# Pieces of the next head's projections placed whole behind one attention unit instead of dealt out matmul by matmul

## The edit

One condition of `fill_plan` is changed. `steps[i][1]` is the number of the next matmul within its piece, so it is zero only at the start of a piece. A unit's share now goes on past its goal until the piece that is begun is finished. Which matmuls there are, their order among themselves, the banks and the copies stay the same; the copy of a piece still stands behind the unit whose share holds its last matmul.

```diff
             for j, n in enumerate(mine):
                 goal = total * (j + 1) / len(mine)
                 plan[n] = []
-                while i < len(steps) and (done < goal or j == len(mine) - 1):
+                while i < len(steps) and (done < goal or steps[i][1] or j == len(mine) - 1):
                     plan[n].append(steps[i][:2])
                     done += steps[i][2]
                     i += 1
```

## What the kernel has to compute

```python
# D_MODEL 2048, BATCH 4, SEQ 2048, HEAD_DIM 128, 16 heads (8 of kind A, 8 of kind B), D_FF 5632
h = h + 0.5 * swiglu(rms_norm(h, g_ffn1[i]), w_ffn1_gu[i], w_ffn1_down[i])
u = rms_norm(h, g_mix[i])
z = u @ w_in[i]
qa, ka, va, qb, kb, vb, fl = jnp.split(z, SPLIT_POINTS, axis=-1)
# A: 64-frame chunks, each sees itself and 8 chunks to the left, plus a learned bias by distance
o_a = chunked_relpos_attention(hd(qa, 8), hd(ka, 8), hd(va, 8), rel_bias[i])
# B: causal; the logit gets F[t] - F[s], F = cumsum(log_sigmoid(fl + b_forget))
o_b = forgetting_attention(hd(qb, 8), hd(kb, 8), hd(vb, 8), fl + b_forget[i])
h = h + jnp.concatenate([o_a, o_b], axis=-1) @ w_out[i]
h = h + 0.5 * swiglu(rms_norm(h, g_ffn2[i]), w_ffn2_gu[i], w_ffn2_down[i])
h = h + sigmoid(rms_norm(h, g_ple[i]) @ w_ple_gate[i]) * (p[i] @ w_ple_proj[i])
out = rms_norm(h, g_final)
```

## Baseline

| | us |
|---|---|
| time, median of 3 runs | 3409.41 |
| the profiled execution's own time | 3410.0 |
| its span, core 7 (late), the slowest | 3408.9 |
| spans of the four late cores | 3403.7 to 3408.9 |
| spans of the four early cores | 3259.9 to 3269.2 |
| core 7: TensorE busy | 3295.3 (97%) |
| core 7: VectorE busy | 1087.1 (32%) |
| core 7: ScalarE busy | 560.3 (16%) |
| core 7: share of the chain that ended last, TensorE | 92% |

### One profiled run, no edit

How to read it: one execution, slowest core, us unless ns; L and a number is a source line. 1 busy time by engine, 2 the same in 40 slices (tenths; PEclk the granted TensorE clock), 3 DMA queues, 4 the chain that set the end, 5 groups by cost and what they waited for, 6 DMA issues and landing times.

```text
span 3408.9 us, 51295 instructions; the slowest of 8 cores (3259.9 to 3408.9 us)
## 1 busy us (share of the span) xinstructions
PE 3295.3 (97%) x19909; PEld 1767.9 (52%) x19909; DVE 1087.1 (32%) x1946; ACT 560.3 (16%) x1034; POOL 273.6 (8%) x521
## 2 busy tenths in 40 slices
PE   4999999999999999999999989999999999999997
PEld 1444444444456444444444446776655666666654
DVE  4312121212265312120212173346644222122175
ACT  3000000000123000000000032346631000000042
POOL 0000000000000000000000000000001110011110
PEclk9999999999999999999999999999999999999998
DMA  6544444444365444444545434444448565566674
GB/s 158 88 79 78 78 75 79 72 80 78 65 161 133 85 76 80 75 75 75 78 78 80 75 65 84 74 89 85 82 81 152 98 104 104 101 99 105 98 138 123
DMA packets 109683, 313.66 MB, mean 92 GB/s; under 512 B 18240, under 2 KB 31488, under 8 KB 109312
## 3 DMA queue, kind: packets, MB, share of 16 engines
q0 software_dynamic: 74560, 270.70, 47.5%
q1 hardware_dynamic: 34880, 39.60, 4.0%
HBM read 569.36 MB, written 11.57 MB: 170 GB/s over the span
## 4 chain that ended last, share of the span: by engine, by line
PE 92%; DVE 3%; DMA 2%; issue 1%; ACT 1%; SPq 0%; DVEq 0%; POOL 0%; ACTq 0%; POOLq 0%
PE bank L431 49%; PE bank L454 23%; PE bank L546 6%; PE bank L538 4%; PE bank L661 2%; PE bank L494 2%; PE bank L686 2%; PE bank L484 1%; DMA H_l<-xT 1%; PE bank L587 1%; PE bank L563 1%; DMA W_l<-wg 1%; DVE t1acc_l L929 1%; DVE H_l L987 1%; PE bank L407 0%
## 5 line engine op out<-in xcount | busy, mean ns | idle before, releaser
L454 PE MATMUL bank<-A_l,W_l 128*128 128x512 bf16 (+1 forms) x4224 | 844.1, 361 | 6.7 <-DVE H_l L987 6.2
L454 PEld LDWEIGHTS bank<-A_l,W_l 128*128 128x128 bf16 x4224 | 411.3, 98 | 437.1 <-issue 19.7
L431 PE MATMUL bank<-X_l,W_l 128*128 128x512 bf16 x2816 | 618.4, 382 | 3.7 <-DVE X_l L941 2.5
L431 PE MATMUL bank<-SX_l,W_l 128*128 128x512 bf16 x2816 | 608.8, 379 | 0.0
L987 DVE SCALAR_TENSOR_TENSOR H_l<-bank,H_l 128x512 f32<-128x512 f32 (+1 forms) x576 | 372.3, 647 | 407.8 <-PE bank L454 405.0
L967 DVE TENSOR_TENSOR A_l<-bank,t1silu_l 128x512 bf16<-128x512 f32 x176 | 121.7, 692 | 1071.6 <-PE bank L431 1071.6
L431 PE MATMUL bank<-Y_l,W_l 128*128 128x384 bf16 x2816 | 459.1, 326 | 0.4 <-DVE Y_l L941 0.4
L431 PEld LDWEIGHTS bank<-X_l,W_l 128*128 128x128 bf16 x2816 | 276.6, 98 | 346.6 <-issue 18.8
L431 PEld LDWEIGHTS bank<-SX_l,W_l 128*128 128x128 bf16 x2816 | 275.5, 98 | 332.0
L431 PEld LDWEIGHTS bank<-Y_l,W_l 128*128 128x128 bf16 x2816 | 275.4, 98 | 183.2 <-issue 1.5
L764 ACT ACTIVATE t1silu_l<-bank 128x512 f32<-128x512 f32 x176 | 105.1, 597 | 1580.7 <-PE bank L431 1580.7
(11 more groups left out here) (104 smaller groups left out, 1595.2 us busy)
## 6 DMA issues: line engine op xcount, KB each, us to landing
W_l<-gu POOLq DMA_DIRECT2D x264, 512.0 KB, 5.4
W_l<-dn POOLq DMA_DIRECT2D x132, 512.0 KB, 5.4
W_l<-wi POOLq DMA_DIRECT2D x62, 512.0 KB, 5.5
H_l<-xT SPq DMA_DIRECT2D x16, 1024.0 KB, 16.7
W_l<-wg POOLq DMA_DIRECT2D x26, 576.0 KB, 5.9
W_l<-wo POOLq DMA_DIRECT2D x26, 512.0 KB, 7.1
out<-H_l SPq DMA_DIRECT2D x8, 768.0 KB, 3.7
B_l<-s_fr SPq DMA_DIRECT2D x8, 384.0 KB, 8.5
```

The source lines that it names most:

```text
L431: ins = nc.tensor.matmul(bank[b0 + half][:, 0:w], lhsT=wt[:, c * 128:(c + 1) * 128], rhs=XN[ph][:, c, a:a + w], start=c == 0, stop=c == 15)
L454: ins = nc.tensor.matmul(bk[:, 0:w], lhsT=wt[:, col:col + 128], rhs=f["a"][:, jl, a:a + w], start=jl == 0, stop=jl == nj - 1)
```

## Expected

It took TensorE on the late core that ends last as the bound. To the time before it added 60 us for heads 8 to 14, 11 for heads 0 to 7 and 5 for copies and outputs: 3485 us, range 3455 to 3512.

## On the chip

New time over old: 1.0252, so slower.

The change made the kernel slower: 3496.53 us (median) against 3410.73 us before, a ratio of 1.0252 with a 95% interval of 1.0229 to 1.0275, or 86 us. The late cores end last as before (spans 3491.5 to 3494.3 us; before 3403.7 to 3408.9), and the early ones grew more, from 3259.9–3269.2 to 3373.2–3378.5 us, without reaching the end.

A forecast was written before the change was run, and what follows sets the result against it.

The forecast's parts named there:

- The main cause: Late cores' attention: chain scores, VectorE, ScalarE, values, about 1.9 us, left uncovered in bare runs; 9.5 us lost a head.
- Where the bare runs lie: Heads 8 to 14: six pieces leave bare runs of 5, 4, 5, 4, 5 and 6 units.
- a run of two is free: Behind a piece two units are ready at once; the third waits until 1.9 us after the piece.
- What a run costs: Bare runs of 3, 4, 5, 6 units take 2.1, 2.7, 3.3, 4.1 us, losing 1.1, 1.3, 1.6, 2.1.
- The run of six: Bare run of six units: sixth waits again; 4.1 us against 2.0 of TensorE's own work, a loss of 2.1.
- the copies and outputs: Drained copies on VectorE and outputs at group ends may add 5 us.
- the 65 us: Bare runs in heads 8 to 14, 60 us, with 5 us for drained copies and outputs at group ends.
- the 11 us: Heads 0 to 7: one run of 3 each in heads 0 to 6, three in head 7; adds 11 us.
- The clock, forecast at nothing: TensorE's clock in the attention: stayed full where TensorE idled in head 15, so nothing was added.

The follow-up runs named there:

- the dealt kernel: Kernel before the change, matmuls dealt out singly, with look-ahead of three units instead of two on the late cores: ratio 0.9969 to before, profiled run 3400.18 us.

## Looking back

### Why the prediction was right

The forecast was 3485 us and slower by over 2%; 3496.5 us was measured, inside the range of 3455 to 3512.

**The main cause.** The loss is TensorE's wait for exponentials in stretches that have no projections left to fill them. Each attention unit hands its scores to VectorE and ScalarE and gets the exponentials back about 1.9 us later; TensorE has only 0.33 us of work of its own in a unit. Dealt out evenly, 0.65 us of projections stood behind each unit and covered the chain. Whole, a piece of 2.6 to 3.6 us stands behind one unit and nothing behind the next three to five: the four to six units from one piece to the next are a bare run. During the piece ScalarE runs out of work (idle 3.8 us in one), after it TensorE does: its waits for exponentials on core 7 grew from 11.5 to 72.8 us. With that wait alone taken away, by values that read a constant tile in place of the exponentials, the kernel with whole pieces took 3423.2 us instead of 3496.5 (3410.7 before the change); the dips of the clock, about 4 us, went with it.

**Where the bare runs lie, and that a run of two is free.** The forecast took pieces behind units 0, 5, 9, 14, 18 and 23 of a head of 29, and a loss only from the third unit of a bare run on, since scores run two units ahead and two are ready. The timeline after shows just that (behind a piece two units go at once and the third stands 1.33 us), and with halves of pieces (runs of two and three) two units passed without a wait, the third waited 0.97 us, and the kernel took about 3450 us.

**What a run costs.** The forecast for runs of 4, 5 and 6 units was 2.7, 3.3 and 4.1 us. In one stretch of six pieces of the trace, from the first scores behind a piece to the next piece, the runs of 4 took 2.69 and 2.74 us, those of 5 took 3.59, 3.40 and 3.51 us, and that of 6 took 5.03 us. All six make 21.0 us against 19.4 forecast. The run of six, behind a piece of values, is the term that was most too small, by 0.9 us. About 0.4 of that lies ahead of its third unit: VectorE copied the piece out first (0.69 us), so that unit came 2.34 us after the piece and not 1.9. The rest is its second wait. The scores of the sixth unit could start only behind the third unit's wait (2406.87 us on core 3), its values came 2.23 us later, and it stood idle for 1.33 us again; the forecast had given the sixth unit 0.8 us over a run of five. A run of five behind the other piece of values had the same copy, its third unit came 2.33 us after the piece, and it still took only 3.51 us. The three runs of five together were too small by 0.6 us. For the copies and outputs the forecast had 5 us in all.

**The sum by heads.** Forecast were 60 us for heads 8 to 14 (29 units each), 5 for copies and outputs, and 11 for heads 0 to 7 (14 units each). Core 7 was 14.9 us late at the end of head 7 and 73.2 us more at the end of head 14. Of the 14.9 us, 2.8 are work done early (at that point a first piece of 3.45 us is done whole, where 0.65 us of it stood before), so heads 0 to 7 lost 12.1 us and heads 8 to 14 lost 76.0. Undisturbed by the clock, one of the latter took 40.2 to 40.5 us against 29.95: some 10.4 us a head, 73 in all. So the mis-sized term is the 65 us, by 8, and the run of six makes most of it (0.9 us in each of seven heads); the 11 us were right within a microsecond or so.

**The clock, forecast at nothing.** That step missed: nothing was added for it, because the clock had stayed full on core 7 where TensorE idled in head 15. On core 7 the granted clock had been 1.00 in every window from 2060 us to the end of the attention, but on core 1, in the same execution of the kernel before, head 15 has a dip. Its windows show busy us of PE, PEld, DVE, ACT and POOL, then the clock, the DMA share and GB/s:

```profile
2490.00:2500.00 10.00, 6.61 (x57) 3.52 (x58) 7.41 (x17) 7.52 (x15) 0.00 (x0) 0.99 0.27 48
2500.00:2510.00 10.00, 7.49 (x56) 4.00 (x55) 5.77 (x12) 7.25 (x14) 0.00 (x0) 0.84 0.01 1
```

After the change core 7 has four short dips in the attention (0.83 in a window of 10 us, say 2360 to 2370, where TensorE had been busy 81% of the window before and 71% in it). Three lie in heads 9, 11 and 13, which took 41.5 to 41.6 us, where heads 8, 10 and 12 took 40.2 to 40.5, so a dip cost about 1.2 us. The fourth comes as head 15 begins, and that head took 0.6 us longer than before; all four cost about 4. A dip is a short spell at the lower of the two levels, 1.2 in place of 2.4 GHz. The Trainium skill (TensorE: Matmul & The Clock Gate, What's actually happening) names these two states of the clock gate. The trace's clock records agree, as each entry is full or half. Head 15 before is one stretch of some 20 us with gaps, and here such a stretch lasts 280. With values that do not wait and with whole pieces three units ahead, no late core shows a dip in these heads; with halves of pieces cores 1 and 3 show one each, about where head 15 begins (0.83 in the window from 2530 to 2540 us), and cores 5 and 7 none. What in the gaps brings the dips stays open.

**What came back.** The attention ended 88.7 us later on core 7, the core only 83.0. TensorE's waits on core 7 from 2600 us on, before and then after, show most of the difference, in the gate stage, the last of the kernel:

```profile
PE bank L686 <- DMA W_l<-wg: 4.8, 3, 2.6
```

```profile
PE bank L686 <- DMA W_l<-wg: 0.7, 1, 0.7
```

Waits of 4.8 us for weights became one of 0.7, about as much as the clock had cost there. The forecast had nothing of it. It holds for core 7 alone, the slowest before: on cores 1, 3 and 5 these waits were 0.3 to 0.4 us before and 0.4 to 1.5 after, and core 3, which ends last after the change, grew by 90.6 us (3403.7 to 3494.3). Why the loads of core 7 came in time after the change stays open.

The Trainium skill (Perfetto Trace Analysis, Matmul Optimizations) says that the matmul engine scales its power with its use, and that it is therefore important that matmuls run back to back in batches. Read as advice to group matmuls, this would have argued for the change, and there the trace does not agree. Dealt out among the units, the matmuls left hardly a gap on core 7 (97% busy from 2060 to 2500 us) and the clock was full there; with 16 to 64 matmuls of one piece in a block came the gaps, and with the gaps the dips. The same blocks without the wait for exponentials showed no dip. The pace within a block was no better: 16 matmuls of 384 columns took 2.60 us from the first to the next unit's start, 0.163 each, as when dealt out four at a time.

### What to carry to other kernels

Where independent matmuls hide a chain through other engines, their value lies in how evenly they stand, not in how many there are: the same matmuls in one block cover the chain once and leave it bare for the rest. Count the units that the look-ahead holds ready (here two) and keep every stretch without filler to that number; halves of a piece still lost 6 us a head, since some runs had three. If blocks can't be avoided, a unit more of look-ahead helps: it took back 48 of 86 us with the same buffers, about as much as halving the blocks did (45).

### What the runs showed of the hardware

The clock's dips were not expected. On core 7, a TensorE that was 97% busy from 2060 to 2500 us kept the full clock, and one that was 69 to 88% busy over windows of 10 us for some 280 us dropped three times for a few us, at about 1.2 us of cost each, and once more as head 15 began. Busy time alone doesn't tell the cases apart: with halves of pieces it was 66 to 90% busy over such windows, and the clock of core 7 stayed full. And the look-ahead of three needed no further bank or buffer: with three banks of scores, the dealt kernel gained 0.31% (0.17 to 0.45%) by it, 4.0 us of that in head 15 (21.8 us between the ends of heads 14 and 15 before, 17.7 with it).
